# Attention with scores computed keys by queries, maxima as extra rows of the product, sums over keys on GpSimd

## The chip, the cores and the metric

The kernel runs on one core of a Trainium2 chip. The metric is the device time of one execution in microseconds. TensorE is called PE here, VectorE DVE, ScalarE ACT, GpSimd POOL, and the queue that starts most transfers SP.

## The reference

One layer of a diffusion backbone over 1024 latent tokens and 256 context tokens, model width 1024. A combined projection feeds a long convolution (512 channels) and an attention; both go through one output projection with a gated residual; an expert-choice mixture of 16 experts follows. The change lies in the attention:

```python
def attend(q, k_all, v_all):
    s = jnp.einsum("bqgrd,bkgd->bgrqk", q, k_all, preferred_element_type=F32) * (HEAD_DIM ** -0.5)
    p = jax.nn.softmax(s, axis=-1).astype(v_all.dtype)
    return jnp.einsum("bgrqk,bkgd->bqgrd", p, v_all)
```

There are 8 query heads of width 64 over 2 key heads, 1024 queries, and 1280 keys (1024 latent, 256 of the context). Everything is float32. The long convolution's last part is an inverse transform by products with cosine and sine tables, and a mixing of its classes for each of 4 groups of 128 channels.

## The kernel before

The program is written by hand for each engine; engines meet only at semaphores. Its stages follow one another: filters and modulation, the query, key and value projection, the convolution's projection and forward transform, the inverse transform, the attention, the output projection with the router, and the experts, whose weights stream through a ring of 13 buffers and take the last 1500 us of the span.

Exact products in float32 are made from the fast type fp32r: a number is kept as a high part and a low part. Keys are transposed into kT_hi (the high parts twice, rows 0 to 63 and 64 to 127) and kT_lo; queries into qT, whose rows 0 to 63 are high parts and 64 to 127 low parts. So one product with kT_hi adds high and low queries by high keys, and one with kT_lo adds the low keys.

Attention goes over 4 pairs r of heads (head r of each key head, hh = 0 or 1), and in each over 16 steps s: a step is one head hh, one tile of 128 queries, all 1280 keys. `scores` (L1000 on) makes queries by keys in three PSUM banks, with two sets of three banks in turn. DVE takes the negated maximum of each query (L1835). ACT takes the exponential with that bias and sums it (L1397). DVE inverts the 128 sums (L1839), POOL multiplies all 1280 columns by them (L789). Four steps later (LAG) PE transposes the probabilities, ten tiles of 128x128 through banks 6 and 7 (L1026), and ACT (L1408) and DVE (L1830) copy them to probT. After eight steps `values` (L1010) multiplies the value rows with probT, and DVE copies the result into mix_at (L1844). I call these eight steps, 512 queries of two heads, a unit; there are 8 units.

The order is written out: `schedule` gives the rounds of transposes of each step, `over_pairs` runs the first pair, a loop of two pairs, the last pair, and a tail. The next pair's queries are split inside a pair: ACT writes high parts (`high_q`, after step 8), DVE low parts (`low_q`, L1791, after step 9), and PE transposes them in four rounds (L990) which ACT copies to qT (L1381).

Ahead of it stands the inverse transform: for each channel group PE fills four banks (L974, L980), ACT copies them to zs (L1370), and DVE mixes them (L1806 to L1818) into mix_hy. Attention's first scores wait for the last group's zs, its queries, and DVE's mixing. Behind it, ACT and DVE split mix_at and the output weights wo into high and low parts (L1424, L1454, L1854, L1888) and PE projects (L311 to L313); all three wait until mix_at is complete. SP loads the first four tiles of wo when the inverse transform ends, the others when attention ends.

## Time and profile before

| | |
|---|---|
| times of the runs, us | 2447.82, 2450.42, 2452.09 (median 2450.42) |
| profiled execution, own time | 2444.95 us |
| its span | 2443.1 us |
| PE busy in the span | 2300.2 us (94%) |
| DVE, ACT, POOL busy | 1791.4 (73%), 1502.7 (62%), 327.3 us (13%) |
| POOL's multiplication of the probabilities, L789 | 64 instructions, 148.8 us |
| transposes of the probabilities, L1026 | 640 instructions, 95.5 us busy |
| maxima, L1835 | 64 instructions, 95.3 us |

The profile is of one execution. Matmuls are pipelined, so their busy times overlap and the distance between starts is the price of one. "Idle before" gives how long an engine did nothing ahead of an instruction and what released it.

### The profile page before, as it was taken

To read this page: it belongs to the slowest core of one execution; us is meant where nothing else is said; L and a number is where in the kernel's file an instruction comes from. 1 tells how busy PE (TensorE), PEld (TensorE's weight loads), DVE (VectorE), ACT (ScalarE), POOL (GpSimd) and SP (SyncE) were. 2 spreads that over 40 slices of the span, in tenths; PEclk is the share of its full clock that TensorE was granted. 3 is DMA by queue.
4 is the path that set the end of the run, shared out by engine and by line. 5 is a ranking of instruction groups with operands and counts; after the bars stand their busy time and mean duration, and the time that the engine had idled before them with its cause. 6 is when DMAs were issued, how large, how long until landed. Compare 5 with 4: busy or idle time off the path is not lost.

```text
span 2443.1 us, 28201 instructions
## 1 busy us (share of the span) xinstructions
PE 2300.2 (94%) x10814; PEld 1787.4 (73%) x10814; DVE 1791.4 (73%) x1545; ACT 1502.7 (62%) x1512; POOL 327.3 (13%) x205
## 2 busy tenths in 40 slices
PE   7998998979998957999999999999999999999998
PEld 4367884556665746888888888888888888888886
DVE  5256445365554458889889889898898898898895
ACT  2165210256664434768768768768778778777774
POOL 0037002146561000000000000000000000000000
PEclk9999999989999978999999999999999999999999
DMA  7864104010001356999999999999999999999994
GB/s 251 314 203 117 56 26 170 9 37 1 0 1 52 129 220 239 354 366 392 368 368 397 359 372 397 366 364 397 366 366 396 364 367 393 366 375 388 365 371 139
DMA packets 216954, 646.16 MB, mean 264 GB/s; under 512 B 17369, under 2 KB 46557, under 8 KB 216195
## 3 DMA queue, kind: packets, MB, share of 16 engines
q1 hardware_dynamic: 210058, 622.86, 68.6%
q0 software_dynamic: 5888, 20.97, 3.1%
q8 instruction: 79, 1.29, 0.2%
q10 hardware_dynamic: 888, 0.70, 0.1%
q14 instruction: 41, 0.33, 0.0%
HBM read 615.12 MB, written 20.97 MB: 260 GB/s over the span
## 4 chain that ended last, share of the span: by engine, by line
PE 66%; issue 14%; POOL 6%; DVE 5%; ACT 5%; POOLq 2%; DMA 1%; DVEq 0%; ACTq 0%; SPq 0%
PE psum L311 19%; PE psum L313 19%; PE psum L312 19%; POOL prob L789 5%; PE psum L225 3%; ACT hring L1487 2%; DVE lring L1954 1%; PE psum L1158 1%; ACT xf L1467 1%; PE psum L236 1%; DVE hidT_lo L1974 1%; POOL rtmp L758 1%; ACT hidT_hi L1499 1%; POOLq L751 1%; POOLq L760 1%
## 5 line engine op out<-in xcount | busy, mean ns | idle before, releaser
L1954 DVE TENSOR_TENSOR lring<-wring,hring 128x2048 fp32r<-128x2048 f32 (+1 forms) x544 | 1143.8, 2130 | 164.1 <-ACT hring L1487 162.3
L1487 ACT ACTIVATE hring<-wring 128x2048 fp32r<-128x2048 f32 (+1 forms) x544 | 967.9, 1792 | 320.9 <-PE psum L313 304.0
L311 PE MATMUL psum<-hring,xe_hi 128*128 128x512 f32 (+1 forms) x1408 | 548.0, 389 | 3.3 <-ACT xf L1467 3.3
L313 PE MATMUL psum<-hring,xe_lo 128*128 128x512 f32 (+1 forms) x1408 | 542.9, 386 | 0.0
L312 PE MATMUL psum<-lring,xe_hi 128*128 128x512 f32 (+1 forms) x1408 | 542.0, 385 | 0.0
L311 PEld LDWEIGHTS psum<-hring,xe_hi 128*128 128x128 f32 x1408 | 264.4, 188 | 55.3 <-issue 3.7
L313 PEld LDWEIGHTS psum<-hring,xe_lo 128*128 128x128 f32 x1408 | 264.2, 188 | 51.8
L312 PEld LDWEIGHTS psum<-lring,xe_hi 128*128 128x128 f32 x1408 | 264.5, 188 | 49.0
L311 PE MATMUL psum<-hring,hidT_hi 128*128 128x512 f32 x672 | 263.4, 392 | 5.3 <-DVE hidT_lo L1974 5.3
L313 PE MATMUL psum<-hring,hidT_lo 128*128 128x512 f32 x672 | 261.6, 389 | 0.0
L312 PE MATMUL psum<-lring,hidT_hi 128*128 128x512 f32 x672 | 261.5, 389 | 0.0
L808 POOL DMA_INDIRECT out<-yb,slot_i x16 | 52.1, 3258 | 1418.2 <-DVE yb L1984 1418.2
L789 POOL TENSOR_TENSOR prob<-prob,prcp 128x1280 f32<-128x1280 f32 x64 | 148.8, 2338 | 108.5 <-DVE prcp L1839 107.5
L311 PEld LDWEIGHTS psum<-hring,hidT_hi 128*128 128x128 f32 x672 | 126.1, 188 | 35.0 <-DVE hidT_lo L1974 9.3
L313 PEld LDWEIGHTS psum<-hring,hidT_lo 128*128 128x128 f32 x672 | 126.1, 188 | 26.5
L312 PEld LDWEIGHTS psum<-lring,hidT_hi 128*128 128x128 f32 x672 | 126.1, 188 | 25.7
L1408 ACT ACTIVATE probT<-psum 128x512 f32<-128x512 f32 x128 | 70.7, 595 | 79.3 <-PE psum L1026 79.3
L1026 PE MATMUL psum<-ident,prob 128*128 128x128 f32 x640 | 95.5, 277 | 16.0 <-DVE probT L1830 7.7
L1835 DVE TENSOR_REDUCE nmax<-psum 128x1 f32<-128x1280 f32 x64 | 95.3, 1490 | 20.6 <-PE psum L1004 20.5
L1026 PEld LDWEIGHTS psum<-ident,prob 128*128 128x128 f32 x640 | 72.7, 141 | 38.0 <-ACT probT L1408 15.0
L1003 PE MATMUL psum<-kT_hi,qT 128*128 128x512 f32 (+1 forms) x192 | 82.9, 432 | 5.8 <-ACT prob L1397 5.1
L1397 ACT ACTIVATE prob<-psum,nmax 128x1280 f32<-128x1280 f32 x64 | 85.2, 1331 | 1.0
(302 smaller groups left out, 2798.5 us busy)
## 6 DMA issues: line engine op xcount, KB each, us to landing
wring<-in_w_down SPq DMA_DIRECT2D x160, 1024.0 KB, 7.5
wring<-in_w_gate SPq DMA_DIRECT2D x128, 1024.0 KB, 9.1
wring<-in_w_up SPq DMA_DIRECT2D x128, 1024.0 KB, 9.0
wring<-in_w_gate SPq DMA_DIRECT2D x128, 352.0 KB, 4.0
wring<-in_w_up SPq DMA_DIRECT2D x128, 352.0 KB, 5.7
wmod<-in_w_mod SPq DMA_DIRECT2D x24, 1024.0 KB, 7.1
wring<-in_w_down SPq DMA_DIRECT2D x16, 512.0 KB, 7.8
wh<-in_w_in SPq DMA_DIRECT2D x12, 512.0 KB, 4.0
```

Of the source, the lines that this page charges most:

```text
L225: last = pe.matmul(psum[:, :], fm[:, j, c:c + P], src[:, w, j * HYW:(j + 1) * HYW], start=(n == 0), stop=(n == len(mm) - 1))
L311: pe.matmul(ps, hi, w_hi, start=first, stop=False)
L312: pe.matmul(ps, hi, w_lo, start=False, stop=False)
L313: return pe.matmul(ps, lo, w_hi, start=False, stop=last)
L789: pool.tensor_tensor(prob[:, m, :], prob[:, m, :], prcp[:, m:m + 1].to_broadcast([P, KT * P]), ALU.mult).then_inc(S["pn_ok"], 1)
L1003: pe.matmul(ps, q, kT_hi[:, hh, a * P:z * P], start=True, stop=False)
L1026: last = pe.transpose(bank[6 + k % 2][:, (kt - a) * P:(kt - a + 1) * P], prob[:, b % 4, kt * P:(kt + 1) * P], ident[:, :])
L1397: act.activation(prob[:, e % 4, :], psum[:, SET * (e % 2):SET * (e % 2) + KT * P], ACT.Exp, bias=nmax[:, e % 4:e % 4 + 1], accum_out=psums ...
L1408: last = act.activation(probT[:, b // 4 % 2, a:z, (b % 4) * P:(b % 4 + 1) * P], bank[6 + k % 2][:, 0:(z - a) * P].rearrange("p (a b) -> p ...
L1487: last = act.activation(hring[u % RH][:, 0:c], wring[u % RW][:, 0:c], ACT.Copy)
L1835: v.tensor_reduce(nmax[:, s % 4:s % 4 + 1], psum[:, SET * (s % 2):SET * (s % 2) + KT * P], AX.X, ALU.max, negate=True).then_inc(S["mx_ok"], 1)
L1954: last = v.tensor_tensor(l[:, 0:c], w[:, 0:c], hi[:, 0:c].bitcast(fp32), ALU.subtract)
```

## The change

Scores are made keys by queries. A unit u is again 512 queries of two heads, but its ten steps kt go over tiles of 128 keys: `turned_scores` has the key tile as the stationary side and all 512 queries moving, and its result, after the exponential, is already the form that `values` needs. No transposes of probabilities, no copies of them, and no multiplication by the inverse sums remain.

The exponential needs each query's maximum, which now runs along columns. So PE makes the scores of the next unit queries by keys as well, with the high keys alone, in banks 0 to 2, one tile of 128 queries in each of the steps 0 to 7 (`scores`); DVE takes the negated maxima (`maximum`); PE turns four of them into four rows (`maxima_rows`); and DVE multiplies these rows with a pattern of ones in blocks (blk, a new input of 4 x 512) into rows 64 to 67 of a second query tile qm (`maximum_rows`), whose rows 0 to 63 are a copy of qT's (`query_rows`). The same rows of kT_lo hold ones. The second product of the turned scores reads rows 0 to 67 and so subtracts the maximum.

POOL adds the ten exponentials of each head into acc; PE adds over the partitions with a product of ones (`denominators`, two products a unit, after step 1 of the next unit); DVE takes the reciprocal of 128 x 512 sums and multiplies the values with it (`divide`, queued behind maximum 1). probT is a ring of four key tiles. Loops over pairs are gone; all is written out.

The first four query transposes (units 0 and 1) move into the inverse transform of the last channel group; that group's mixing on DVE moves into unit 0, a quarter after every second maximum. Ahead of unit 0 all eight scores for its maxima are made, in both sets of banks, with five products of the identity behind each. The tiles wo, qs and qT change place, and two sets of semaphores are shared with the ring of expert weights.

```diff
@@ tiles @@
-    qs = at("qs", [P, 2, TT, 2, HD], 56, fp32r)
-    qT = at("qT", [P, 2, SEQ], 64, fp32r)
-    prob = at("prob", [P, 4, KT * P], 159)
-    probT = at("probT", [P, 2, KT, 512], 179)
-    nmax = at("nmax", [P, 4], 219)
-    psums = at("psums", [P, 4], 219.125)
-    prcp = at("prcp", [P, 4], 219.25)
-    names3 = """kshi_ok kslo_ok kT_ps kT_ok qshi_ok qslo_ok s_ps mx_ok p_ok rs_ok pn_ok t_ps te_ok td_ok
-        pv_ps pve_ok at_free""".split()
+    qs = at("qs", [P, 2, TT, 2, HD], 139, fp32r)
+    qT = [at(f"qT{i}", [P, 2, 512], 147 + 4 * i, fp32r) for i in range(3)]
+    qm = [at(f"qm{i}", [P, 2, 512], kb, fp32r) for i, kb in enumerate((159, 163, 210))]
+    PR = 4
+    probT = at("probT", [P, PR, 2, 512], 182)
+    acc = at("acc", [P, 2, 2, 512], 198)
+    blk = at("blk", [P, 4, P], 206)
+    rden = at("rden", [P, 512], 208)
+    nmax = at("nmax", [P, 2, 2, 4], 222)
...
@@ sync @@
+        sp.dma_start(blk[HD:HD + 4, :, :], t["blk"].rearrange("r (a b) -> r a b", b=P)).then_inc(S["blk_in"], 16)
...
@@ gpsimd @@
-        with pool.Fori(0, NPAIR * STEPS // 4) as g:
-            for m in range(4):
-                pool.wait_ge(S["rs_ok"], g * 4 + m + 1)
-                pool.tensor_tensor(prob[:, m, :], prob[:, m, :], prcp[:, m:m + 1].to_broadcast([P, KT * P]),
-                                   ALU.mult).then_inc(S["pn_ok"], 1)
+        for u in range(NU):
+            if u >= 2:
+                pool.wait_ge(S["den_ps"], u - 1)
+            for kt in range(1, KT):
+                for hh in (0, 1):
+                    pool.wait_ge(S["ex_ok"], tile_of(u, kt, hh) + 1)
+                    total, now = acc[:, u % 2, hh, :], probT[:, (u * KT + kt) % PR, hh, :]
+                    so_far = probT[:, u * KT % PR, hh, :] if kt == 1 else total
+                    last = pool.tensor_tensor(total, so_far, now, ALU.add)
+                last.then_inc(S["sum_ok"], 1)
+                pool.drain()
...
@@ tensor @@
+        def query_transposes(u, hh, ps):
+            pe.wait_ge(S["qslo_ok"], u // 2 * 2 + hh + 1)
+            if u >= 2:
+                pe.wait_ge(S["qT_ok"], 2 * u + hh)
+                need(pe, "nm_ok", 2 * u - 2)
+                need(pe, "mix_ok", u - 2)
+            for j in range(4):
+                last = pe.transpose(ps[:, j * P:(j + 1) * P],
+                                    qs[:, hh, 4 * (u % 2) + j, :, :].rearrange("p a b -> p (a b)").bitcast(fp32),
+                                    ident[:, :])
+            last.then_inc(S["qT_ps"], 1)
...
+                if c == HC - 1 and k2 == 2:
+                    pe.wait_ge(S["z_ok"], HC - 1)
+                    for q in range(4):
+                        query_transposes(q // 2, q % 2, bank[q])
...
+        def scores(u, s, first):
+            hh, qt = s // 4, s % 4
+            if s % 4 == 0:
+                pe.wait_ge(S["qT_ok"], 2 * u + hh + 1)
+            for ps, (a, z) in zip(range(first, first + 3), THIRDS):
+                last = pe.matmul(bank[ps][:, 0:(z - a) * P], qT[u % 3][:, hh, qt * P:(qt + 1) * P],
+                                 kT_hi[:, hh, a * P:z * P], start=True, stop=True)
+            last.then_inc(S["s_ps"], 1)
+        def maxima_rows(u, hh):
+            pe.wait_ge(S["mx_ok"], 8 * u + 4 * hh + 4)
+            need(pe, "nm_ok", 2 * u + hh)
+            need(pe, "mix_ok", u - 1)
+            pe.wait_ge(S["qT_ok"], min(2 * u + 4, 2 * NU))
+            pe.matmul(bank[7][HD:HD + 4, 0:P], nmax[:, u % 2, hh, :], ident[:, :], start=True, stop=True
+                      ).then_inc(S["nm_ps"], 1)
+        def turned_scores(u, kt, hh):
+            n = tile_of(u, kt, hh)
+            if kt == 0:
+                pe.wait_ge(S["nm_ok"], 2 * u + hh + 1)
+            need(pe, "ex_ok", n - 1)
+            ks = slice(kt * P, (kt + 1) * P)
+            pe.matmul(bank[3 + hh][:, :], kT_hi[:, hh, ks], qT[u % 3][:, hh, :], start=True, stop=False)
+            pe.matmul(bank[3 + hh][:, :], kT_lo[0:KROWS, hh, ks], qm[u % 3][0:KROWS, hh, :], start=False, stop=True
+                      ).then_inc(S["st_ps"], 1)
+        def values(u, kt):
+            if kt == 0:
+                need(pe, "mix_ok", u - 1)
+            for hh in (0, 1):
+                pe.wait_ge(S["ex_ok"], tile_of(u, kt, hh) + 1)
+                last = pe.matmul(bank[5 + u % 2][hh * HD:(hh + 1) * HD, :], v_all[:, kt, hh * HD:(hh + 1) * HD],
+                                 probT[:, (u * KT + kt) % PR, hh, :], start=(kt == 0), stop=(kt == KT - 1))
+            last.then_inc(S["pv_ps"], 1)
+        def denominators(u):
+            pe.wait_ge(S["sum_ok"], (u + 1) * (KT - 1))
+            need(pe, "nm_ok", min(2 * u + 4, 2 * NU))
+            need(pe, "mix_ok", u)
+            for hh in (0, 1):
+                last = pe.matmul(bank[7][hh * HD:(hh + 1) * HD, :], ones[:, 0:HD], acc[:, u % 2, hh, :], start=True, stop=True)
+            last.then_inc(S["den_ps"], 1)
+        pe.wait_ge(S["kone_ok"], 1)
+        pe.wait_ge(S["qT_ok"], 4)
+        for s in range(8):
+            if s == 1:
+                pe.wait_ge(S["z_ok"], HC)
+            need(pe, "mx_ok", s - 1)
+            scores(0, s, 3 * (s % 2))
+            if s >= 1:
+                for _ in range(5):
+                    pe.matmul(bank[6][:, 0:P], ident[:, :], ident[:, :], start=True, stop=True)
+            if s == 5:
+                maxima_rows(0, 0)
+        maxima_rows(0, 1)
+        for u in range(NU):
+            ahead = u + 1 < NU
             for kt in range(KT):
                 for hh in (0, 1):
+                    turned_scores(u, kt, hh)
+                if ahead and kt < 8:
+                    pe.wait_ge(S["mx_ok"], 8 * (u + 1) + kt)
+                    scores(u + 1, kt, 0)
+                if kt > 0:
+                    values(u, kt - 1)
+                elif u > 0:
+                    values(u - 1, KT - 1)
+                if kt == 1 and u > 0:
+                    denominators(u - 1)
+                if kt in (3, 5) and u + 2 < NU:
+                    query_transposes(u + 2, kt // 4, bank[7])
+                if kt == 7 and ahead:
+                    maxima_rows(u + 1, 0)
+                if kt == 9 and ahead:
+                    maxima_rows(u + 1, 1)
+        values(NU - 1, KT - 1)
+        denominators(NU - 1)
+        pe.wait_ge(S["mix_ok"], NU)
...
@@ scalar @@
+        high_q(0)
         for c in range(HC):
+            if c == HC - 1:
+                for q in range(4):
+                    queries_out(q // 2, q % 2, bank[q])
...
+        high_q(1)
+        for u in range(NU):
+            for kt in range(KT):
+                for hh in (0, 1):
+                    g = u * KT + kt
+                    act.wait_ge(S["st_ps"], tile_of(u, kt, hh) + 1)
+                    if g >= PR:
+                        act.wait_ge(S["pv_ps"], g - PR + 1)
+                        act.wait_ge(S["sum_ok"], summed(g - PR))
+                    act.activation(probT[:, g % PR, hh, :], bank[3 + hh][:, :], ACT.Exp).then_inc(S["ex_ok"], 1)
+                if kt in (4, 6) and u + 2 < NU:
+                    queries_out(u + 2, kt // 6, bank[7])
+            if u % 2 == 1 and u + 3 < NU:
+                high_q((u + 3) // 2)
+        act.wait_ge(S["mix_ok"], NU)
...
@@ vector @@
+        v.tensor_copy(kT_lo[HD:KROWS, :, :].rearrange("p a b -> p (a b)"),
+                      ones[HD:KROWS, 0:1].to_broadcast([KROWS - HD, NKV * KT * P])).then_inc(S["kone_ok"], 1)
...
+        for c in range(HC - 1):
+            for stage in range(4):
+                mix_channels(c, stage)
+            if c == 0:
+                low_q(0)
+        def maximum(u, s, first):
+            hh, qt = s // 4, s % 4
+            v.wait_ge(S["s_ps"], 8 * u + s + 1)
+            v.tensor_reduce(nmax[:, u % 2, hh, qt:qt + 1], psum[:, first * 512:first * 512 + KT * P], AX.X, ALU.max,
+                            negate=True).then_inc(S["mx_ok"], 1)
+        def query_rows(u, hh):
+            v.wait_ge(S["qT_ok"], 2 * u + hh + 1)
+            v.tensor_copy(qm[u % 3][0:HD, hh, :], qT[u % 3][0:HD, hh, :].bitcast(fp32))
+        def maximum_rows(u, hh):
+            v.wait_ge(S["nm_ps"], 2 * u + hh + 1)
+            v.tensor_tensor(qm[u % 3][HD:KROWS, hh, :].rearrange("p (a b) -> p a b", b=P),
+                            bank[7][HD:KROWS, 0:P].unsqueeze(1).to_broadcast([KROWS - HD, 4, P]), blk[HD:KROWS, :, :],
+                            ALU.mult).then_inc(S["nm_ok"], 1)
+        def divide(u):
+            v.wait_ge(S["den_ps"], u + 1)
+            v.reciprocal(rden[:, :], bank[7][:, :])
+            v.tensor_tensor(mix_at[:, u // 2, u % 2 * 512:(u % 2 + 1) * 512], bank[5 + u % 2][:, :], rden[:, :], ALU.mult
+                            ).then_inc(S["mix_ok"], 1)
+        v.wait_ge(S["blk_in"], 16)
+        for s in range(8):
+            maximum(0, s, 3 * (s % 2))
+            if s in (3, 4):
+                query_rows(0, s - 3)
+            if s == 5:
+                maximum_rows(0, 0)
+        maximum_rows(0, 1)
+        low_q(1)
+        for u in range(NU):
+            for s in range(8):
+                if u + 1 < NU:
+                    maximum(u + 1, s, 0)
+                    if s in (4, 5):
+                        query_rows(u + 1, s - 4)
+                if u == 0 and s % 2 == 0:
+                    mix_channels(HC - 1, s // 2)
+                if u > 0 and s == 1:
+                    divide(u - 1)
+                if s == 7 and u + 1 < NU:
+                    maximum_rows(u + 1, 0)
+                    maximum_rows(u + 1, 1)
+            if u % 2 == 1 and u + 3 < NU:
+                low_q((u + 3) // 2)
+        divide(NU - 1)
...
```

## Rows read from the trace of the kernel before

**Rows 1.** Busy time by stretch, two units: length, each engine's busy us, granted clock, DMA.

```profile
541.64:571.90 30.26, 29.29 (x181) 20.79 (x181) 16.44 (x26) 20.26 (x35) 18.47 (x9) 1.00 0.00 1
571.90:606.10 34.20, 30.38 (x174) 20.75 (x176) 19.05 (x28) 21.02 (x36) 19.66 (x9) 0.95 0.00 1
```

**Rows 2.** Groups by form, the maxima: count, busy us, mean ns, idle before.

```profile
L1835 DVE TENSOR_REDUCE nmax<-psum 128x1 f32<-128x1280 f32 x64 | 95.3, 1490 | 20.6 <-PE psum L1004 20.5
```

**Rows 3.** Timeline: start us, length us, engine, line, operation, idle before and releaser.

```profile
541.64 8.80 PE L1010 MATMUL psum<-probT,v_all 128*64 128x512 f32 x40 [0.90 <-ACT prob L1397]
...
561.39 0.29 PE L1004 MATMUL psum<-kT_lo,qT 128*128 128x256 f32 x1
...
561.72 1.49 DVE L1835 TENSOR_REDUCE nmax<-psum 128x1 f32<-128x1280 f32 x1 [0.29 <-PE psum L1004]
...
601.89 0.41 DVE L1830 COPY probT<-psum 128x256 f32<-128x256 f32 x1
...
602.36 1.12 PE L1026 MATMUL psum<-ident,prob 128*128 128x128 f32 x4 [2.56 <-DVE probT L1830]
...
783.04 0.39 PE L313 MATMUL psum<-wo_hi,ms_lo 128*128 128x512 f32 x1
783.26 0.39 PE L311 MATMUL psum<-wo_hi,ms_hi 128*128 128x512 f32 x1
```

**Rows 4.** Groups by form on DVE, reciprocals of 1, 11, 4 columns and a product.

```profile
L1869 DVE TENSOR_TENSOR gmix<-psum,gate_b 128x512 f32<-128x512 f32 x16 | 10.3, 683 | 10.1 <-PE psum L313 10.1
L1839 DVE RECIPROCAL prcp<-psums 128x1 f32<-128x1 f32 x64 | 9.8, 153 | 2.3 <-ACT prob L1397 2.3
...
L1695 DVE RECIPROCAL qst<-qst 128x11 f32<-128x11 f32 x7 | 1.6, 228 | 2.0 <-ACT qst L1320 2.0
...
L1615 DVE RECIPROCAL invn<-psum 128x4 f32<-128x4 f32 x1 | 0.2, 171 | 0.0
```

**Rows 5.** POOL's elementwise work: one group by form, then the timeline.

```profile
L749 POOL TENSOR_TENSOR qn<-qn,head_g 128x512 f32<-128x512 f32 x8 | 13.4, 1676 | 17.9 <-DVE qn L1703 17.9
...
187.99 0.87 POOL L761 TENSOR_TENSOR qk_all<-rtmp 128x320 f32 x1 [0.24 <-issue]
...
427.45 1.26 POOL L772 TENSOR_TENSOR yspec<-prod 128x512 f32<-128x512 f32 x1 [4.38 <-DVE prod L1776]
...
428.67 1.27 POOL L773 TENSOR_TENSOR yspec<-prod 128x512 f32<-128x512 f32 x1
...
441.02 3.96 DVE L1780 TENSOR_TENSOR ks_lo<-qk_all,ks_hi 128x1280 fp32r<-128x1280 f32 x2
...
441.18 2.44 POOL L772 TENSOR_TENSOR yspec<-prod 128x512 f32<-128x512 f32 x1 [4.38 <-DVE prod L1776]
```

**Rows 6.** The low halves of queries, then stretches around idles of PE.

```profile
598.57 3.40 DVE L1791 TENSOR_TENSOR qs<-qk_all,qs 128x512 fp32r<-128x512 f32 x2
...
602.30:606.10 3.80, 3.74 (x14) 3.09 (x16) 1.98 (x5) 1.91 (x3) 2.25 (x1) 0.55 0.00 0
536.15:541.64 5.49, 2.04 (x13) 1.65 (x13) 5.21 (x6) 2.73 (x6) 3.06 (x2) 1.00 0.00 0
942.10:948.70 6.60, 3.38 (x15) 2.81 (x16) 2.45 (x4) 6.44 (x12) 0.96 (x1) 1.00 0.30 82
```

**Rows 7.** Timeline at both ends of attention, and a channel group's mixing.

```profile
487.00 2.10 DVE L1806 TENSOR_TENSOR ztmp<-zs 128x256 f32<-128x256 f32 x6 [4.87 <-ACT zs L1370]
...
492.87 1.28 DVE L1818 SCALAR_TENSOR_TENSOR mix_hy<-ysum,invn,x_all 128x1024 f32<-128x1024 f32 x1
...
496.93 2.06 ACT L1370 ACTIVATE zs<-psum 128x512 f32<-128x512 f32 x4 [9.96 <-PE psum L980]
...
500.38 1.94 PE L990 MATMUL psum<-ident,qs 128*128 128x128 f32 x8 [3.48 <-DVE qs L1791]
...
765.96 0.69 DVE L1844 COPY mix_at<-psum 128x512 f32<-128x512 f32 x1 [8.99 <-PE psum L1010]
```

**Rows 8.** Transfers by issue: KB each, median us from issue to landing.

```profile
ident<-in_ident SPq DMA_DIRECT2D x1, 64.0 KB, 2.8
```

260 lines of the change are left out of this document (44 added, 216 removed).

## The prediction

> **What bounds the kernel now.** I read the page's slices first, to see that PE is busy in nearly all of them and that the attention lies between 496 and 766 us; then the busy times by stretch, the groups by form inside it, and the timeline at the seams. The reader is to see that attention is a ring of small waits and not one full engine: a unit (half of a pair: 512 queries of two heads) takes 30.3 us where nothing disturbs it and 34.2 us where the low halves of the next queries are made, with PE busy 29.3 and 30.4, DVE 16 to 19, ACT 20 to 21, GpSimd 18 to 20 [rows 1]. In the longer unit two DVE subtractions take 3.40 us, PE idles 2.56 us behind them, and the granted clock is then 0.55, nearly the lower of the two levels (1.2 and 2.4 GHz) [rows 3, 6]. So any change that takes PE work out gains only until DVE or GpSimd takes the place. Nothing behind attention can hide the end of it: mix_at's last copy at 765.96 releases the split of the projection's operand [rows 7], and the rest of the kernel follows.
>
> **The prices.** PE: 512 columns of fp32r cost 0.225 us (two starts 0.22 apart), 256 columns half, the value products of a unit 8.8 (so 0.86 per key tile) [rows 3]; a transpose 0.12, the keep-alive product 0.23 (8 and two passes of 128 columns at the same rate, an estimate). Hand-over PE to DVE: the last 256-column product starts at 561.39, the reduction at 561.72, 0.33 later; DVE to PE: a copy ends at 602.30, PE starts at 602.36, 0.06 [rows 3]. DVE: one maximum 1.49 [rows 2].
>
> **What goes and what comes, by unit.** PE before: 80 transposes of probabilities, 8 x 2 x 1280 columns of scores, values 8.8. PE after: turned scores 10 x 4 x 0.225 = 9.0 (the same products, keys as rows), scores for the maxima with the high keys alone 8 x 0.57 = 4.6, values 8.6, one sum over partitions (four passes, two at a time, as a key tile of values) 0.86, query transposes 0.94, two small products that turn the maxima 0.3: 24.3 us. ACT: 20 exponentials of 512 PSUM columns; no row has that form, and four copies of this size take 2.06 with overlapping starts [rows 7], so 0.52 to 0.6 each: 12.0, plus 1.8 for queries, 13.8, half of the unit. It would have to be 1.3 us each to bind. DVE: 8 x 1.49, two copies of 64x512 (0.4 each, an estimate from a copy of 0.41 for 256 PSUM columns, at most 0.7), two products with the block pattern 0.69 each, as one of 128x512 from PSUM [rows 4], and the division. GpSimd: 18 additions of 128x512 and 9 drains.
>
> **The division.** No reciprocal of 512 columns is in the trace. Lower bound: an ordinary op of 512 PSUM columns, 0.68. But reciprocals of 1, 4 and 11 columns take 153, 171 and 228 ns [rows 4]: from 4 to 11 that is 8.1 ns a column, so 512 would be 0.228 + 501 x 0.0081 = 4.3 us (3.9 by the slope from 1 to 11). I take 4.3. It is queued in DVE at step 1 of each unit, behind maximum 1 and ahead of maximum 2, and scores have one set of banks, so PE's scores 3 wait for maximum 2.
>
> **GpSimd's additions.** Two SBUF inputs of 512: 1.26 and 1.27 us, starts 1.22 apart, when DVE is quiet; 2.44 when DVE subtracts with two SBUF inputs; a drain costs 0.2 (gap 0.24); another form of 512 averages 1.68 beside a busy DVE [rows 5]. I take 1.22 + 1.26 + 0.18 = 2.66 for a key tile, 9 x 2.66 = 23.9 a unit. The Trainium skill (GPSIMD Engine Reference, Specifications) says the SBUF interfaces are contended by DVE instructions with two SBUF inputs or in a two-port mode. The rows agree for the first kind; by the rule, the maxima, which read PSUM, would leave the additions alone, and that makes the slow rival below less likely.
>
> **A steady unit, from the start of scores 1 (t = 0).** Values to 1.43, denominators to 2.29. DVE: reciprocal 2.55 to 6.85, drain, product 0.69 to 7.6, maximum 2 to 9.1. Meanwhile PE did turned scores 2, scores 2, values 1 and turned scores 3 up to 5.5 and waits to 9.15: 3.7 us lost, an idle of about 3.5. Scores 3 to scores 4: 0.57 + 0.86 + 0.47 + 0.90 = 2.80; a step without transposes 2.33, the same as the loop of one maximum (0.45 + 0.33 + 1.49 + 0.06 = 2.33, so both are full). Scores 5 at 14.28, 6 at 17.08, 7 at 19.41. From there 0.57 + 0.86 + 0.15 + 0.90 + 0.86 + 0.90 + 0.86 + 0.15 = 5.25 to the second turning of maxima at 24.66; DVE's rows 0.26 + 0.69, hand-over 0.06, turned scores 0.45: scores 0 of the next unit at 26.1, scores 1 at 28.45. **A unit is 28.5 us** against 32.2 (mean of 30.3 and 34.2). GpSimd in it: key tile 4 arrives at 11.9, six tiles of 2.66 end at 27.9, before PE asks for the sums at 29.9: hidden, by 2 us. The low halves of queries come after units 1 and 3: 3.40 us [rows 6], of which 2.1 show.
>
> **The stage as a whole.** The last inverse transform ends at about 496.9 (its copies start at 496.93 [rows 7]); 16 query transposes now stand inside it: 498.8. What went behind it were a 3.48 us idle, 8 transposes and queries out [rows 7]. The second set of banks comes free at 501.1; the first maximum waits also for the block pattern (8 KB), first in SP's queue; the nearest row, 64 KB, landed in 2.8 us [rows 8], so 501.7, and every us more moves all that follows. Then steps of 0.57 + 5 x 0.23 = 1.75 from 503.3: scores 7 at 512.2, its maximum to 514.4, rows 515.6, scores 0 of unit 1 at 516.2. In unit 0 DVE also gets the last channel group's mixing in four pieces (before, from 487.00 to 494.15, 7.15 us [rows 7]) and low halves (1.4, GpSimd idle). Following its queue (maximum 0 ends 518.4, maximum 2 524.4, 4 530.4, 6 536.4, 7 539.2) PE's next scores 0 is at about 543.1; the mixing has two SBUF inputs and meets GpSimd, for which I add 3 (0 to 7, by the stretch of rows 5): 546.1. Six units of 28.45, plus 2 x 2.1, less 0.8 for the transposes that unit 6 lacks: 720.2. The last unit has no scores ahead, so GpSimd's pace shows: it begins at 722.9 and ends at 746.8, denominators and hand-over 747.9, reciprocal 752.2, product 753.0. Before it is 766.65. **Gain 13.7 us.** The projection behind starts after an idle of PE in both. Own time of the profiled execution 2444.95 - 13.7 = 2431.3; the median of the runs shown, 2450.42, lies 5.5 above it, so I carry the ratio over: 2437.
>
> **Rivals.**
> *Clock.* PE idles 3.5 us in each of six units. After 2.56 us [rows 3] the clock was 0.55 for 3.8 us, which costs some 1.6; a stretch with 2.55 idle elsewhere, and one of 6.6 us with only 3.4 busy, stayed at 1.00 [rows 6]; after 3.48 eight transposes took 1.94, twice their 0.94 [rows 7]. So rows go both ways at this length. If every stall does it, 6 x 1.6 = 9.6: 2441 on the profile's scale, 2446 as a median, no change to speak of. The Trainium skill (TensorE: Matmul & The Clock Gate, "HAM oscillation") tells, in my words, of kernels whose recurring gaps between bursts of products put the array back to the lower clock each time; that speaks for this rival, and only some of the idles here agree.
> *Cheap reciprocal.* At 0.69 the stall is gone (period 24.85): 6 x 3.6 + 3.6 = 25 more, 2412. For it: the one ordinary price; against it: the slope. The Trainium skill (VectorE: DVE Perf Modes, "First, the fixed hardware budget") has the reciprocal iterate with a repeat count of 8, which agrees with the slope and takes chance from this rival.
> *GpSimd becomes the bound (slower).* Denominators wait in PE's queue ahead of everything of step 2, so a late sum stops PE. With p for a key tile the unit is 10.5 + 6p once that passes 28.45, that is p over 3.0; the last unit grows by 9(p - 2.66). The sum 6(6p - 17.95) + 9(p - 2.66) passes the gain of 13.7 plus 5 at p = 3.34, an addition of 1.57 us. At 1.68 and 0.2 for the drain, p = 3.56: 28.6 - 13.7 = 14.9 slower, 2465. For it: 1.68 and 2.44 beside a busy DVE [rows 5]; against: DVE here reads PSUM nearly all the time.
> *The code does not do what it says.* Unlikely; the edits remove every transpose of probabilities.
>
> **Chances.** Forecast 0.45; clock 0.20; GpSimd bound 0.15; cheap reciprocal 0.10; several smaller misses either way 0.10. Range 2408 to 2464: from just under the cheap reciprocal to just under the GpSimd case. A measurement of this kernel tells about 0.2%, 5 us, from no change. Faster: 0.42 of the forecast, the 0.10, 0.04 of the clock case, 0.03 of the rest: 0.59. Same: 0.03 + 0.15 + 0.04 = 0.22. Slower: 0.19.
>
> **What would show it.** In the profile after: RECIPROCAL of 128x512 at 4.3 us; PE idle of 3.5 us once a unit ahead of the scores of the maxima, released by DVE's maximum; units of 28.5 us; additions of 1.25 us on GpSimd and no wait of the denominators for them; ACT under half busy; the last mix_at product to about 753; granted clock 1.00 in the units. An addition over 1.6, clock under 0.95 in the units, or a reciprocal near 0.7 would make it wrong, each on the side told above. The stages before 484 and after the attention should keep their lengths.

## The result, and the profile after

The changed kernel takes **2462.94 us** (median, 2460.04 to 2466.53) where the kernel before, run beside it, takes 2451.18 (2447.82 to 2453.1): a ratio of **1.005, 95% interval 1.0037 to 1.0063**. It is slower by 12 us; the forecast was 14 us faster. The span of the profiled execution grew from 2443.1 to 2458.8 us. The page's busy times hide this:

```profile
PE 2310.6 (94%) x10436; PEld 1748.2 (71%) x10436; DVE 1816.0 (74%) x1458; ACT 1437.4 (58%) x1416; POOL 360.7 (15%) x285
```

TensorE issues 378 products fewer and is busy 10 us longer. The last product into mix_at, 765.96 us before [rows 7], stands at 778.36, so most of the loss lies in the attention stage. About 1.2 us of it came from upstream, and 3.3 are added downstream, where the traces of the kernels below, with the same code there, lie anywhere from 1677.2 to 1683.2 us (1676.5 before, 1679.8 changed); how much of the 3.3 belongs to the change is open.

Stretches of the changed kernel (length, then busy us of PE, PEld, DVE, ACT and POOL, granted clock, DMA), as [rows 1] of before: the first unit (its end taken at the first reciprocal), the second, a quiet one, one with the clock down, the last.

```profile
516.00:562.60 46.60, 38.70 (x138) 19.11 (x138) 31.95 (x35) 14.44 (x26) 25.98 (x20) 0.85 0.00 1
562.60:595.80 33.20, 30.70 (x121) 15.22 (x121) 21.29 (x16) 13.09 (x24) 22.79 (x19) 0.95 0.00 0
595.80:626.80 31.00, 28.94 (x121) 14.43 (x122) 19.19 (x15) 11.94 (x22) 22.27 (x18) 1.00 0.00 1
...
658.50:691.10 32.60, 30.55 (x121) 15.14 (x122) 19.21 (x15) 11.95 (x22) 22.28 (x18) 0.95 0.00 1
751.10:779.00 27.90, 19.23 (x72) 7.49 (x72) 8.05 (x4) 8.68 (x16) 20.94 (x17) 0.92 0.00 1
```

No unit is at 28.5 us. The quiet one takes 31.0, with TensorE busy 28.9 of it: before, a unit took 30.26 or 34.20 with 29.3 and 30.4 busy [rows 1]. The engine from which the change was to lift work, TensorE, is as full as it was. GpSimd, at 22.3, binds no unit but the last.

Timeline of the changed kernel, a plain step on PE (no query transposes in it), from 604.81 on, with the stall ahead of scores 3 above it (start, length, idle before and who ended it), and the division on DVE; the lines of before beside which it is read are [rows 3, 4]:

```profile
601.59 0.85 PE L953 MATMUL psum<-kT_hi,qT 128*128 128x512 f32 x3 [1.94 <-DVE nmax L1787]
...
604.81 0.75 PE L953 MATMUL psum<-kT_hi,qT 128*128 128x512 f32 x3
605.49 1.08 PE L983 MATMUL psum<-probT,v_all 128*64 128x512 f32 x4
606.50 0.50 PE L973 MATMUL psum<-qT,kT_hi 128*128 128x512 f32 x1
606.84 0.40 PE L974 MATMUL psum<-qm,kT_lo 68*128 68x512 f32 x1
...
607.55 0.63 PE L953 MATMUL psum<-kT_hi,qT 128*128 128x512 f32 x2
...
626.80 3.36 DVE L1804 RECIPROCAL rden<-psum 128x512 f32<-128x512 f32 x1 [0.39 <-PE psum L993]
```

From 604.81 to 607.55 is a step: 2.74 us, where 2.33 was forecast, and no idle is shown in it. Read the starts, not the lengths: from the scores to the values 0.68 (forecast 0.565), the values 1.01 (0.86), the first product behind them 0.34 instead of 0.225. The three streams left out start 0.23 to 0.24 apart. The stall is 1.94, not 3.5, and the reciprocal 3.36, not 4.3.

The first unit, timeline of the changed kernel, DVE and PE:

```profile
519.10 5.11 DVE L1762 TENSOR_TENSOR ztmp<-zs 128x256 f32<-128x256 f32 x6
525.82 1.44 PE L953 MATMUL psum<-kT_hi,qT 128*128 128x512 f32 x3 [3.60 <-DVE nmax L1787]
538.04 1.49 DVE L1770 TENSOR_TENSOR ysum<-ysum,ztmp 128x256 f32<-128x256 f32 x1
544.00 1.44 PE L953 MATMUL psum<-kT_hi,qT 128*128 128x512 f32 x3 [3.41 <-DVE nmax L1787]
```

The six mixing operations that took 2.10 us before [rows 7] take 5.11 beside GpSimd's additions, TensorE stands still for 3.60 us, and its next three scores take 1.44 us instead of 0.75: the granted clock is 0.50 there, the lower of the clock's two levels. Between scores 0 of unit 1 (516.90; forecast 516.2) and the next scores 0 (557.18) lie 40.3 us, forecast 29.9.

The end, timeline of the changed kernel, GpSimd, PE and DVE:

```profile
768.46 2.48 POOL L732 TENSOR_TENSOR acc<-acc,probT 128x512 f32<-128x512 f32 x2 [0.16 <-issue]
771.10 2.48 POOL L732 TENSOR_TENSOR acc<-acc,probT 128x512 f32<-128x512 f32 x2 [0.16 <-issue]
773.63 1.25 PE L993 MATMUL psum<-acc,ones 128*64 128x512 f32 x4 [4.55 <-POOL acc L732]
774.92 3.36 DVE L1804 RECIPROCAL rden<-psum 128x512 f32<-128x512 f32 x1 [19.70 <-PE psum L993]
```

In the last unit GpSimd's key tile of 2.64 to 2.67 us is the pace, and TensorE waits 4.55 us for the sums.

### The profile page after: what moved, and what is told of

The parts are those of the page before. It is cut to its first block, busy times and chain, and to the rows that moved or that the text cites. A ratio compares the mean times of both kernels' runs of the same rounds, so it can differ in the third digit from the quotient of the medians.

```text
span 2458.8 us, 27107 instructions
## 1 busy us (share of the span) xinstructions
PE 2310.6 (94%) x10436; PEld 1748.2 (71%) x10436; DVE 1816.0 (74%) x1458; ACT 1437.4 (58%) x1416; POOL 360.7 (15%) x285
## 3 DMA queue, kind: packets, MB, share of 16 engines
q8 instruction: 79, 1.29, 0.2%
## 4 chain that ended last, share of the span: by engine, by line
PE 75%; DVE 8%; issue 6%; ACT 5%; DMA 2%; POOLq 2%; POOL 1%; DVEq 0%; ACTq 0%; SPq 0%
PE psum L312 19%; PE psum L314 19%; PE psum L313 19%; PE psum L226 3%; PE psum L983 3%; ACT hring L1445 2%; PE psum L942 2%; PE psum L973 2%; PE psum L953 1%; DVE lring L1939 1%; PE psum L974 1%; DVE rden L1804 1%; PE psum L1130 1%; ACT xf L1425 1%; DVE nmax L1787 1%
## 5 line engine op out<-in xcount | busy, mean ns | idle before, releaser
L312 PE MATMUL psum<-hring,hidT_hi 128*128 128x512 f32 x672 | 264.1, 393 | 5.5 <-DVE hidT_lo L1959 5.5
L314 PE MATMUL psum<-hring,hidT_lo 128*128 128x512 f32 x672 | 262.3, 390 | 0.0
L313 PE MATMUL psum<-lring,hidT_hi 128*128 128x512 f32 x672 | 262.3, 390 | 0.0
L1371 ACT ACTIVATE probT<-psum 128x512 f32<-128x512 f32 x160 | 88.1, 595 | 167.6 <-PE psum L974 167.4
L732 POOL TENSOR_TENSOR acc<-acc,probT 128x512 f32<-128x512 f32 x128 | 161.4, 1281 | 55.7 <-ACT probT L1371 55.0
L312 PEld LDWEIGHTS psum<-hring,hidT_hi 128*128 128x128 f32 x672 | 126.5, 188 | 35.3 <-DVE hidT_lo L1959 9.5
L1787 DVE TENSOR_REDUCE nmax<-psum 128x1 f32<-128x1280 f32 x64 | 95.4, 1491 | 59.3 <-PE psum L953 52.3
L983 PE MATMUL psum<-probT,v_all 128*64 128x512 f32 x320 | 89.2, 637 | 0.0
L312 PE MATMUL psum<-hT_hi,wh_hi 128*128 128x512 f32 x192 | 75.8, 395 | 4.9 <-DVE wh_lo L1629 4.9
L313 PE MATMUL psum<-hT_lo,wh_hi 128*128 128x512 f32 x192 | 75.5, 393 | 0.0
L314 PE MATMUL psum<-hT_hi,wh_lo 128*128 128x512 f32 x192 | 75.4, 393 | 0.0
```

What stands on the lines that cost most here:

```text
L312: pe.matmul(ps, hi, w_hi, start=first, stop=False)
L313: pe.matmul(ps, hi, w_lo, start=False, stop=False)
L314: return pe.matmul(ps, lo, w_hi, start=False, stop=last)
L732: last = pool.tensor_tensor(total, so_far, now, ALU.add)
L983: last = pe.matmul(bank[5 + u % 2][hh * HD:(hh + 1) * HD, :], v_all[:, kt, hh * HD:(hh + 1) * HD], probT[:, (u * KT + kt) % PR, hh, :], st ...
L1371: act.activation(probT[:, g % PR, hh, :], bank[3 + hh][:, :], ACT.Exp).then_inc(S["ex_ok"], 1)
```

## The experiments

My theory from this profile was: (a) the first unit loses some 10 us to the mixing beside GpSimd's additions and to the clock behind the two stalls, (b) a step of TensorE pays some 0.4 us for changes between kinds of products, (c) the reciprocal costs a stall of 1.94 us in six units, (d) the last unit goes at GpSimd's pace. Stage times below are from the traces: from the start of scores 1 of unit 0 to the first product into mix_at (it holds the rest of the prologue and all of the first unit), then the periods between these products. "Stage" is from those scores to the last such product.

| kernel | ratio to before | to first product | periods, us | stage |
|---|---|---|---|---|
| changed | 1.0050 | 64.0 | 33.2 31.0 31.7 32.6 31.0 29.0 23.8 | 276.3 |
| mixing one stage per unit | 1.0031 | 55.7 | 36.9 31.0 32.3 32.5 30.9 29.0 24.3 | 272.6 |
| copy for reciprocal | 0.9966 | 59.3 | 29.5 28.8 29.5 28.8 28.8 26.8 24.5 | 255.9 |
| extra product by the values | 1.0079 | 62.3 | 34.3 32.5 32.8 32.5 34.1 32.2 24.8 | 285.6 |
| extra product between turned scores | 1.0058 | 62.0 | 32.8 32.8 32.8 34.4 34.4 30.9 24.5 | 284.5 |
| no waits at the values | 1.0059 | 64.0 | 33.3 31.0 31.7 32.6 31.0 29.0 23.7 | 276.1 |
| short product first | 1.0054 | 62.0 | 33.2 32.5 31.7 30.9 30.9 30.6 24.6 | 276.5 |
| reciprocal in four | 0.9974 | 70.6 | 29.3 29.1 29.3 29.1 29.1 18.8 23.8 | 259.2 |
| mixing spread singly | 1.0004 | 51.3 | 31.7 31.0 31.7 32.5 31.0 29.0 24.0 | 262.3 |
| weights of 128 for values | 1.0144 | 60.5 | 36.4 36.4 36.4 36.4 36.4 34.4 24.1 | 301.1 |
| additions of 16 columns | 0.9982 | 52.4 | 32.4 32.5 32.4 32.5 32.4 30.5 18.9 | 264.1 |
| narrow extra product | 1.0127 | 64.3 | 35.3 35.3 35.3 35.3 35.3 33.4 23.8 | 298.1 |
| all three together | 0.9922 | 60.2 | 29.9 29.2 29.3 29.1 29.1 27.2 11.0 | 245.1 |

(In the two kernels with the reciprocal in four, the product stands behind maximum 5, some 10 us later in a unit; the last two periods show that shift. The column to the first product lies between 60.5 and 64.3 us in kernels whose first unit is the changed one's, or nearly, so differences of 2 us in it say nothing; the copy's 59.3 holds a division that is 2.67 us shorter.)

### The mixing moved, one stage per unit

```
-                if u == 0 and s % 2 == 0:
-                    mix_channels(HC - 1, s // 2)
...
                     maximum_rows(u + 1, 0)
+                    if u < 4:
+                        mix_channels(HC - 1, u)
                     maximum_rows(u + 1, 1)
```

> The last channel block's mixing leaves the first unit: its four stages run one per unit in units 0 to 3, on VectorE between the two multiplications that prepare the next unit's maxima, where VectorE sat idle 3.7 us per unit in the changed kernel. Theory (the first unit took 40.5 us instead of 31 because the mixing, 5.1 + 3 x 1.5 us beside GpSimd's additions, held the maxima back, TensorE idled 3.4 to 3.6 us twice and its granted clock fell): the first unit shrinks to 31 to 33 us, the later ones stay, the kernel gains 7 to 10 us over the changed one, 2453 to 2456 us, about equal to the kernel before. Rival (the first unit is long because of the granted clock that the prologue leaves behind, whatever VectorE does): it stays at 38 us or more and the gain is under 3 us.

Ratio 1.0031 (1.0021 to 1.0042) against 1.0050 of the changed kernel: 5 us, between the two expectations. The time to the first product fell by 8.3 us, so the mixing is what made the first unit long; the next unit took 3.6 more, and I had sized the gap wrong. Timeline of this kernel, DVE and PE:

```profile
540.47 6.42 DVE L1762 TENSOR_TENSOR ztmp<-zs 128x256 f32<-128x256 f32 x6
547.71 0.50 PE L973 MATMUL psum<-qT,kT_hi 128*128 128x512 f32 x1 [2.96 <-DVE qm L1798]
549.09 1.97 PE L983 MATMUL psum<-probT,v_all 128*64 128x512 f32 x4
```

Six operations take 6.42 us here, more than the 3.7 us of the gap; TensorE waits 2.96 us for the second rows and then gives 1.97 instead of 1.08 us to the values. The same happens with the next stage in the second unit, where TensorE waits 2.96 us again.

### The reciprocal left out

```
-            v.reciprocal(rden[:, :], bank[7][:, :])
+            v.tensor_copy(rden[:, :], bank[7][:, :])
```

> The inversion of the denominators is left out: a copy of 128x512 out of PSUM (estimate 0.7 us, from the product beside it) stands in its place. Theory (scores 3 wait for the reciprocal, 1.94 us per unit in six units, and the last unit ends with 3.36 us of it): the stall ahead of scores 3 vanishes, units of 31.0 us become 29.1, the kernel gains 6 x 1.9 + 2.7 = 14 us, up to 17 if the half clock of 666 to 671 us goes too; 2446 to 2449 us. Rival (VectorE's cadence is covered and the next wait takes the place, GpSimd's additions at 23 us per unit or the exponentials): under 5 us.

Ratio 0.9966 (0.9954 to 0.9979): 20.6 us by the ratios, 20.4 of the stage. That is 3.6 us over the upper end of 17, and the table shows why: not only do quiet units go from 31.0 to 28.8, those of 33.2 and 32.6, which the clock had lengthened, do too. The rival (another wait takes the place) falls. So the reciprocal is worth 2.2 us a unit, 2.67 at the end, and the clock behind its stall.

### An extra product, beside the values or between turned scores

```
             ks = slice(kt * P, (kt + 1) * P)
+            if hh == 0:          # the second kernel: hh == 1
+                pe.matmul(bank[3 + hh][:, 0:P], ident[:, :], ident[:, :], start=True, stop=True)
             pe.matmul(bank[3 + hh][:, :], kT_hi[:, hh, ks], qT[u % 3][:, hh, :], start=True, stop=False)
```

> One more fp32 product (identity by identity, 128 columns, its result overwritten) stands ahead of the turned scores of head 0, so right behind the fp32 values: no new change between fp32 and fp32r products. Keep-alive products of this form took 0.18 to 0.2 us each in a row, so 80 of them add 14 to 16 us, less what falls into the stall ahead of scores 3 (up to 0.4 us in each of six units): +12 to +16 us over the changed kernel, 2475 to 2479 us, in every theory. It is the base for the next run.

> The same extra product, now ahead of the turned scores of head 1, so between two fp32r products: two new changes of kind per key tile. Theory (the plain step of TensorE takes 2.74 us instead of the forecast 2.33 because each change between fp32r and fp32 products costs 0.1 to 0.2 us): 0.25 to 0.4 us more per key tile than the run beside it, 80 x that = +20 to +32 us over it. Rival (the extra 0.4 us of a step belongs to the semaphore waits or to the exponentials' pace, not to the change of kind): the two runs agree within 3 us.

Ratios 1.0079 (1.0058 to 1.0101) and 1.0058 (1.0041 to 1.0074): 7 and 2 us over the changed kernel, too coarse to read; the stages grew by 9.3 and 8.2. The undisturbed units tell more: 32.5 beside the values, 32.8 between turned scores, against 31.0. That is 0.155 and 0.18 us per key tile, a difference of 0.03 where (b) wanted 0.25 to 0.4. **The change between fp32r and fp32 is not what a step pays for**: the price per step, 0.4 us, does not come back when two more such changes are put in. Both costs were also under the 12 to 16 us expected of the first, since part fell into the stall (now 1.51 and 1.48 us) and the last unit has GpSimd's pace. The PE timeline, first beside the values, then between turned scores:

```profile
638.41 0.49 PE L974 MATMUL psum<-ident 128*128 128x128 f32 x2
638.65 0.48 PE L975 MATMUL psum<-qT,kT_hi 128*128 128x512 f32 x1
638.97 0.39 PE L976 MATMUL psum<-qm,kT_lo 68*128 68x512 f32 x1
```

```profile
638.24 0.40 PE L976 MATMUL psum<-qm,kT_lo 68*128 68x512 f32 x1
638.48 0.39 PE L974 MATMUL psum<-ident 128*128 128x128 f32 x2
638.62 0.48 PE L975 MATMUL psum<-qT,kT_hi 128*128 128x512 f32 x1
638.93 0.40 PE L976 MATMUL psum<-qm,kT_lo 68*128 68x512 f32 x1
```

Between fp32r products nothing is paid on entry (0.24 from 638.24, as for any stream of 512), and the extra product with the one behind it takes 0.14 + 0.31, which is 0.22 more than a stream: two passes of 128 columns, each a quarter of the 0.43 us that one of 512 takes with wide values (below), and nothing else. Beside the values it is 0.24 + 0.32 in place of the 0.34 there was, again 0.22. So a step grew by 0.22 in both, and the units by less, since the stall took some of it.

### The values' waits, and the order of the thirds

```
-                pe.wait_ge(S["ex_ok"], tile_of(u, kt, hh) + 1)
+                if (u, kt) == (NU - 1, KT - 1):
+                    pe.wait_ge(S["ex_ok"], tile_of(u, kt, hh) + 1)
```

> The two semaphore waits ahead of the two value products of a key tile are dropped; the turned scores ahead of them in the queue have already waited for the same exponentials, so nothing else changes. The look behind: an extra fp32 product between two fp32r ones cost no more than one beside the values (units of 32.8 and 32.5 us), so the change of kind is not the 0.4 us per step. Inside the step the two value products took 0.48 and 0.53 us from start to start where the kernel before had 0.44 in rows of twenty without waits. Theory A (a wait ahead of a product keeps its weight load from running ahead): the values fall to 0.9 us, 0.10 to 0.15 us per key tile, units 29.5 to 30 instead of 31.0, 8 to 12 us less in all, 2451 to 2455 us. Theory B (the price lies with the operands' kind or shape): units stay at 31.0 and the time within 1 us of the changed kernel.

Ratio 1.0059 (1.0042 to 1.0076), the quiet units 30.97 as before, the values 0.47 and 0.53: waits that are met already cost nothing. Theory A falls.

```
-            for ps, (a, z) in zip(range(first, first + 3), THIRDS):
+            for ps, (a, z) in ((first + 2, THIRDS[2]), (first, THIRDS[0]), (first + 1, THIRDS[1])):
```

> The three products of a score tile go in the order 256, 512, 512 columns instead of 512, 512, 256. In the changed kernel the values start 0.21 us after the 256-column product, where half of 0.235 us would be 0.12. Theory A (a stream of 256 columns is too short to cover the weight load of the product behind it, and the values' load is the longer one since fp32 weights are loaded twice): ahead of the values 0.235 us for 512 columns, the 256-column product now costs 0.12 to 0.15, 0.06 to 0.09 us less per step, 70 steps, 4 to 6 us in all. Theory B (the product costs 0.21 us wherever it stands, or the values' start does): within 1 us of the changed kernel.

Ratio 1.0054 (1.0037 to 1.0072), quiet units 30.94. The time is that of theory B; in the trace the short product takes 0.12 us in its new place, and the values start 0.33 behind the last product of 512 columns, whose stream is 0.235. So the price is not that a short stream fails to cover the values' weight load; about 0.09 us is paid on entering the values, whether 256 or 512 columns stand ahead.

### The width of the weights

What sets the values apart is that their weights have 64 columns (the rows say 128*64) and those of the products around them 128. Two kernels ask this, one from each side.

```
-                last = pe.matmul(bank[5 + u % 2][hh * HD:(hh + 1) * HD, :], v_all[:, kt, hh * HD:(hh + 1) * HD],
-                                 probT[...], start=(kt == 0), stop=(kt == KT - 1))
+                last = pe.matmul(bank[5 + u % 2][:, :], v_all[:, kt, :],
+                                 probT[...], start=(kt == 0 and hh == 0), stop=(kt == KT - 1 and hh == 1))
```

> Both heads' value products use all 128 columns of v as weights and accumulate into all 128 rows of the bank, so the values of the two heads are added up instead of kept apart; streams, waits and kinds of data stay. In the changed kernel the two value products take 0.48 and 0.53 us, the step's start into them costs 0.10 us more than a stream (0.33 behind 512 columns when the short product was put first) and the fp32r product behind them 0.34 instead of 0.235, 0.40 us over homogeneous prices per step. Theory W (the price is the change between a weight tile of 128 columns and one of 64): most of it goes, a plain step is 2.35 to 2.5 us instead of 2.74, units 27 to 29. Theory K (the price is the change between fp32r and fp32 products): the step stays within 0.05 us of 2.74.

```
+            if hh == 1:
+                pe.matmul(bank[3 + hh][HD:P, 0:P], ident[:, HD:P], ident[:, :], start=True, stop=True)
```

> As the run with an extra fp32 product between the two heads' turned scores, but with 64 columns of weights instead of 128 (the stream stays 128 columns). With 128 columns of weights it added 1.82 us to a unit of ten key tiles, 0.14 us for itself and 0.08 at the product behind it. Theory W (changing the width of the weight tile costs about 0.1 us each way): 0.1 to 0.2 us more per key tile than with the wide one, units 33.8 to 34.8 instead of 32.8. Theory K (the kind of data alone counts): units 32.8 within 0.2.

With wide values the whole is slower (1.0144, units of 36.4), which neither theory had. The reason is that products with 64 columns of weights go side by side, two at a time. In the changed kernel the four value passes start in pairs, at 605.49 and 605.97, 0.007 us apart within a pair, and the first two of their weight loads each carry a wait for exponentials, one for each head: it is a pass of head 0 and a pass of head 1 that run together, not the two passes of one product. With wide values the four passes follow one another, 0.43 us each, 1.71 in all. But the entry and the exit are free. The PE timeline of wide values, with the weight load (PEld) of the first of them, then of the narrow extra product, then PE and PEld of the changed kernel:

```profile
605.60 0.28 PE L953 MATMUL psum<-kT_hi,qT 128*128 128x256 f32 x1
605.60 0.30 PEld L983 LDWEIGHTS psum<-probT,v_all 128*128 128x128 f32 x2
605.72 1.02 PE L983 MATMUL psum<-probT,v_all 128*128 128x512 f32 x2
...
607.00 0.59 PE L983 MATMUL psum<-probT,v_all 128*128 128x512 f32 x1
...
607.67 0.39 PE L974 MATMUL psum<-qm,kT_lo 68*128 68x512 f32 x1
```

```profile
604.04 0.40 PE L976 MATMUL psum<-qm,kT_lo 68*128 68x512 f32 x1
604.37 0.19 PEld L974 LDWEIGHTS psum<-ident 128*64 128x64 f32 x2 [0.37 <-issue]
604.38 0.43 PE L974 MATMUL psum<-ident 128*64 128x128 f32 x2
604.74 0.50 PE L975 MATMUL psum<-qT,kT_hi 128*128 128x512 f32 x1
605.08 0.40 PE L976 MATMUL psum<-qm,kT_lo 68*128 68x512 f32 x1
606.28 0.85 PE L953 MATMUL psum<-kT_hi,qT 128*128 128x512 f32 x3 [0.80 <-DVE nmax L1789]
```

```profile
605.49 0.20 PEld L983 LDWEIGHTS psum<-probT,v_all 128*64 128x64 f32 x4 [0.25 <-issue]
605.97 0.60 PE L983 MATMUL psum<-probT,v_all 128*64 128x512 f32 x2
```

Wide: the values start 0.12 behind the start of the stream of 256 (0.21 in the changed kernel), and from the last pass to the second product behind it are 0.67 us, just 0.43 and 0.235. Narrow: the way into the extra product is 0.33 instead of 0.24, itself 0.36 instead of 0.14, and 0.34 instead of 0.31 behind it, about 0.35 us more per key tile than its wide twin. Its unit is 35.3 us, over the 33.8 to 34.8 expected and 2.5 over the twin's 32.8; less than ten times 0.35, in part because the stall shrank from 1.48 to 0.80. Theory W holds in what it says of entry and exit, from both sides, and has the size too low.

The weight loads show what happens at such a change. Between products of one width the load starts with the product before (605.60, where the wide values start at 605.72) and is hidden under its stream. Where the width changes, the weight loader idles (0.25 us at 605.49, 0.37 at 604.37) and the load starts only with its own product, on the way in and on the way out; this is so at all such changes in the steady units of these traces, with the semaphore waits and without them.

A step of the changed kernel then comes out as 2.33 + 0.14 on entry (0.09 until the values start, and 0.05 in their first passes, 0.48 instead of 0.43) + 0.20 on exit (0.52 instead of 0.43 from the second passes to the first product behind, and 0.34 instead of 0.235 in that one) + 0.07 (streams of 0.235 instead of 0.225) = 2.74, measured 2.74. Entry and exit together are 0.34, the same as for the narrow extra product.

### GpSimd's additions cut to 16 columns

```
-                    last = pool.tensor_tensor(total, so_far, now, ALU.add)
+                    last = pool.tensor_tensor(total[:, 0:16], so_far[:, 0:16], now[:, 0:16], ALU.add)
```

> GpSimd's additions work on 16 of the 512 columns, so the denominators are left out; its waits and semaphores stay. Theory: in the first unit the mixing takes what it took alone (six operations 2.1 us instead of 5.1, four 1.4 instead of 4), the two stalls of TensorE of 3.60 and 3.41 us fall below 1 us, the first unit is 31 to 33 us instead of 40.5; the units from the second on stay at 31.0 us since TensorE and the reciprocal bound them; the last unit is no longer paced by GpSimd, 19 to 21 us instead of 23.8. In all 13 to 17 us less than the changed kernel. Rival (the additions also slow VectorE's maxima or ScalarE in the steady units): those fall below 30.5 us too.

(acc is filled with ones once ahead of the stage.)

Ratio 0.9982 (0.9971 to 0.9993): 16.7 us under the changed kernel by the ratios, at the upper end of what was expected. The profiled execution, at 2448.31 one of the longer ones of this kernel, is 12.2 shorter in the stage: 11.6 in the time to the first product and 4.9 in the last period, less 4.3 that the periods between have grown. DVE of this kernel:

```profile
520.32 2.11 DVE L1764 TENSOR_TENSOR ztmp<-zs 128x256 f32<-128x256 f32 x6
533.06 0.41 DVE L1772 TENSOR_TENSOR ysum<-ysum,ztmp 128x256 f32<-128x256 f32 x1
```

2.11, as before the change [rows 7]: the stretching is GpSimd's doing, and the rival (steady units fall too) does not stand. The first unit, from scores 0 to scores 0, is 28.7 us instead of 40.3, less than the 31 to 33 expected. One thing I had not expected: every steady unit is 32.4 to 32.5 us, none 31.0. The granted clock is 0.94 or 0.95 in each of them; PE of this kernel behind the stall:

```profile
557.95 1.44 PE L955 MATMUL psum<-kT_hi,qT 128*128 128x512 f32 x3 [1.94 <-DVE nmax L1789]
559.31 1.98 PE L985 MATMUL psum<-probT,v_all 128*64 128x512 f32 x4
```

The same stall of 1.94 us is followed by half speed here (1.44 and 1.98) and by full speed (0.85, 1.08) at 601.59 in the changed kernel. What decides between them is open; it is not the kernel alone, as the eight executions of this one differ too, with a granted clock over the whole from 0.975 (the profiled one) to 0.979 and times from 2450.86 to 2441.28 us.

### The two repairs, and all together

The reciprocal in four pieces of 128 columns; the query transposes go from key tiles 3 and 5 to 6 and 7, since the pieces hold their bank, the first rows of maxima from key tile 7 to 8, and the casts (copies of qT to qm) behind maxima 6 and 7:

```
+        def invert(u, n):
+            v.wait_ge(S["den_ps"], u + 1)
+            v.reciprocal(rden[:, n * P:(n + 1) * P], bank[7][:, n * P:(n + 1) * P])
...
-                if u > 0 and s == 1:
+                if u > 0 and 1 <= s <= 4:
+                    invert(u - 1, s - 1)
+                if u > 0 and s == 5:
                     divide(u - 1)
```

> The whole computation, rearranged: the reciprocal of the denominators runs as four pieces of 128 columns, one behind each of the maxima 1 to 4 of a unit, its product behind maximum 5; the query transposes move to key tiles 6 and 7, the first rows of the maxima to key tile 8, the queries' casts behind maxima 6 and 7. Theory: a piece is 0.84 to 0.95 us, a maximum 1.49, together below TensorE's 2.74 us step, so the wait of 1.94 us ahead of scores 3 is gone in six units; units 29.0 instead of 31.0, and no clock lost behind the wait: 11 to 15 us less than the changed kernel, 2448 to 2452 us; the leaving out of the inversion had given 18.8 us in the trace, of which 2.7 at the very end stay here. Rival (four pieces cost so much more than one, or the late transposes and rows turn into a new wait at the unit's end): under 6 us.

Ratio 0.9974 (0.9962 to 0.9985), 2442.89 us, 18.6 under the changed kernel by the ratios: more than the 11 to 15 expected, since every unit is 29.1 or 29.3, the long ones included. DVE of this kernel:

```profile
626.15 0.95 DVE L1804 RECIPROCAL rden<-psum 128x128 f32<-128x128 f32 x1
627.48 1.49 DVE L1787 TENSOR_REDUCE nmax<-psum 128x1 f32<-128x1280 f32 x1 [0.37 <-PE psum L953]
628.88 0.95 DVE L1804 RECIPROCAL rden<-psum 128x128 f32<-128x128 f32 x1
```

Piece and maximum fit in a step of 2.74 with 0.37 us left, so DVE waits for PE and not PE for DVE. This kernel already beats the one before.

The mixing's 17 operations one at a time (the number is the operation's; key 8 is between the two rows):

```
+        MIX_AT = {(0, 0): (0,), (0, 1): (1,), (0, 2): (2,), (0, 3): (3,), (0, 6): (4,), (0, 8): (5, 6),
+                  (1, 6): (7,), (1, 8): (8, 9), (2, 6): (10,), (2, 8): (11, 12), (3, 6): (13,), (3, 8): (14, 15), (4, 8): (16,)}
...
+                for n in MIX_AT.get((u, s), ()):
+                    mix_one(n)
```

> The 17 operations of the last channel block's mixing are placed singly: in unit 0 one behind each of maxima 0 to 3 and 6, and at most two of them in VectorE's idle stretch between the two multiplications of the rows, there also in units 1 to 4. One took 1.07 us beside GpSimd's additions (6.42 for six), a stretch has 3.7 us and a step 1.25 us free. Theory (a stage of six, 6.4 us, is longer than any gap, so wherever it stands TensorE idles 3 us and its granted clock falls; single ones are hidden): unit 0 takes 31 to 33 us instead of 40.5, no gap of TensorE over 1 us ahead of the second reciprocal, 8 to 10 us less than the changed kernel. Rival (even single ones pile up, since each adds a drain and 1.1 to 1.5 us in a step with 1.25 us free): under 5 us.

Ratio 1.0004 (0.9995 to 1.0014), 2450.97 us, 11.3 under the changed kernel by the ratios, a little more than the 8 to 10 expected: the first product comes 12.7 us sooner, the first unit from scores 0 to scores 0 is 27.6 us, the largest wait of PE for DVE in it is 0.65 us, and the second unit, 31.7 for 33.2, is free of the lowered clock too. DVE of this kernel:

```profile
524.65 0.43 DVE L1794 TENSOR_TENSOR ztmp<-zs 128x256 f32<-128x256 f32 x1
...
527.20 0.82 DVE L1794 TENSOR_TENSOR ztmp<-zs 128x256 f32<-128x256 f32 x1
528.34 1.49 DVE L1815 TENSOR_REDUCE nmax<-psum 128x1 f32<-128x1280 f32 x1 [0.32 <-PE psum L953]
```

Then both, with some of the mixing's operations in other places than above (4 and 5 behind maxima 4 and 5, 6 and 7 between the rows, and so on), and head 1's additions of the last unit on DVE, for which PE's denominators and ACT's exponentials wait too:

```
-                for hh in (0, 1):
+                for hh in (0, 1) if u < NU - 1 else (0,):
                     pool.wait_ge(S["ex_ok"], tile_of(u, kt, hh) + 1)
...
+        def add_last(kt):
+            ...
+            v.tensor_tensor(total, so_far, now, ALU.add).then_inc(S["mx_ok"], 1)
```

> The whole computation with three rearrangements together: the reciprocal in four pieces behind maxima 1 to 4 with the later transposes (measured alone 18 us under the changed kernel by the ratios 0.9974 and 1.0050), the mixing's 17 operations placed singly (alone 11 us under it), and in the last unit the additions of head 1 on VectorE, which has no maxima there, while GpSimd keeps head 0's. Theory: the first two add up since they lie in different units (the first unit and the others), 2434 us; in the last unit GpSimd's key tile falls from 2.67 to about 1.3 us and the wait of 4.55 us ahead of the last denominators to about 1.5, 4 to 6 us more: 2427 to 2431 us, ratio 0.991 to 0.993 to the kernel before. Rival (the last unit is not paced by the additions but by TensorE's or the exponentials' step, or VectorE's additions beside GpSimd's take over 2 us): 2433 to 2436 us.

**2429.09 us, ratio 0.9922 (0.991 to 0.9935)**: by the ratios 31 us under the changed kernel and 19 under the one before, inside the 2427 to 2431 that was expected. The first two repairs overlap a little (29.9 in the second unit, and both had taken out the same lowered clock). Windows of this kernel, the first unit and a later one, and its last unit on GpSimd and DVE:

```profile
516.00:560.87 44.87, 43.38 (x180) 22.26 (x179) 35.10 (x33) 17.72 (x33) 34.92 (x28) 1.00 0.00 1
...
590.81:620.04 29.23, 28.39 (x120) 14.22 (x119) 21.84 (x20) 11.68 (x22) 22.37 (x19) 1.00 0.01 1
```

```profile
737.15 1.27 POOL L732 TENSOR_TENSOR acc<-acc,probT 128x512 f32<-128x512 f32 x1 [0.87 <-ACT probT L1375]
739.81 1.32 DVE L1850 TENSOR_TENSOR acc<-acc,probT 128x512 f32<-128x512 f32 x1 [0.83 <-ACT probT L1375]
742.34 3.39 DVE L1836 RECIPROCAL rden<-psum 128x128 f32<-128x128 f32 x4 [1.22 <-PE psum L995]
```

The clock is 1.00 throughout the stage, no idle of TensorE in the units is over 0.9 us, and the last two periods, 38.2 us, are 4.4 shorter than with GpSimd alone (42.6). Now TensorE is the bound: 28.4 busy of 29.2.

## Why the prediction was wrong, step by step

The time forecast, 2437, was 26 us under the 2463 measured, and the sign was wrong. The time lies 1 us inside the range of 2408 to 2464, but that end of the range was there for GpSimd as the bound, which did not occur: that it held is luck. On the trace's scale the last product was to end at 753.0 and ended at 779.05, 26 us late: 0.7 on reaching scores 0 of unit 1 (1.2 came from upstream), 10.4 in the first unit (40.3 for 29.9), 15.6 in the six steady ones (189.7 for 174.1), less 0.7 in the last.

- **The failed step: TensorE's prices in a steady unit.** "A step without transposes 2.33" was put together from rows of like products in a row: 0.225 for 512 columns and the values' 0.86 from a run of twenty [rows 3]. The run of twenty enters weights of 64 columns once in a unit; the changed kernel does it ten times, at 0.34 us for the way in and out, and its streams between are 0.235. The step was 2.74, with transposes 3.11 against 2.80. The kernel with the copy shows it alone: 28.8 us is a unit without the stall, and the forecast of the same thing, in the cheap-reciprocal rival, was 24.85. That is 3.9 us a unit, some 23 over six units; the reciprocal, cheaper than forecast, gave some 8 of it back (a stall that costs 2.2 a unit for the 3.6 of the forecast). What is left, 31.0 against 28.5 in a quiet unit, is with 15 us more than the whole gain of 13.7. The low halves of queries, forecast to show 2.1 us in two units, show 0.7 (31.7 against 31.0), which about pays for the two periods with the clock down.
- **Contention in the first unit: mis-sized.** The mechanism was there and "I add 3 (0 to 7)"; with the additions cut short the first unit is 28.7 us, so beside them it cost 11.6, outside the bounds. Spreading the mixing gives it back too (12.7 to the first product). The part that was missing is the clock: stalls of 3.60 and 3.41 us, each followed by half speed, granted clock 0.83 from scores 0 to scores 0, and I priced the contention as length on DVE only.
- **The reciprocal: right in mechanism, 4.3 too high.** 3.36 us, inside the bounds of 0.68 and 4.3. From the 128- and 512-column forms, 0.95 and 3.36, a column costs 6.3 ns and the start 0.15, an estimate from two lengths; the slope from 4 to 11 columns gave 8.1. (The slope from 1 to 11 gives 4.0 us, not the 3.9 of the prediction; nothing hung on it.) The stall was placed rightly (ahead of scores 3, released by the maximum) but was 1.94: the reciprocal shorter by 0.9 and PE's steps longer meanwhile.
- **GpSimd: right.** A key tile 2.66 forecast, 2.64 to 2.67 measured; hidden in every unit (22.3 busy of 31.0), the pace of the last one, whose tail (wait, denominators, reciprocal) came near to what was told: 5.5 us from the end of the last addition to the end of the product, forecast 6.2.
- **ScalarE: right**, 0.595 us per exponential within 0.52 to 0.6, 12 us a unit, far from binding.
- **The prologue: right.** Scores 0 of unit 1 forecast at 516.2, measured 516.90; steps 1.70 for 1.75; block pattern 501.43 for 501.7.
- **The clock rival** is partly true, in addition to the forecast and not in its place: two of the six steady periods (33.2 and 32.6) run at 0.95 and are 1.5 us longer than their like (31.7 and 31.0). The Trainium skill (TensorE: Matmul & The Clock Gate, "HAM oscillation") tells of recurring gaps that put the array back to its lower level; in the run with short additions each of six stalls of 1.94 us agrees, in the changed kernel two of six.
- **The slower rival** had a time close to the measured one, 2465, for a reason that did not occur: additions took 1.27 to 1.28 us, not 1.68, and no unit but the last waited for them. Its number being near says nothing for it.

## What to carry to other kernels

Price a step from rows that have the same neighbours, not from a run of like products: here seams of 0.34 us in all between weights of 128 and of 64 columns, ten times a unit, ate a gain that was real in columns. When work is put beside another engine's work that stretches it (here the mixing beside GpSimd's additions), price it with what waits for it, and spread it in pieces shorter than the slack of a step (in pieces of up to 5 us the mixing cost 11.6 us, the same operations singly nothing that shows). A long operation in a queue that feeds the bound engine is worth cutting before the stall it makes is accepted: four reciprocals of 0.95 us in place of one of 3.36 turned a kernel that was 0.5% slower into one 0.26% faster.

## What the runs showed of the hardware

- Going from weights of 128 columns to weights of 64 and back cost TensorE 0.34 us for both ways, in the values and in the narrow extra product alike. The weight load there started with its own product, where between equal widths it started with the product before. Changing between fp32r and fp32 at one width costs nothing that these rows show.
- A pass of an fp32 product of 512 columns takes 0.43 us. Two products with 64 columns of weights each, whose results lie in rows 0 to 63 and 64 to 127, run side by side (starts 0.007 us apart in the changed kernel); the two passes of one product do not, as the narrow extra product, which has no partner, shows (0.16 us apart).
- Vector operations with two SBUF inputs of 256 columns, 0.35 to 0.43 us alone, took 0.82 to 1.50 us where they met GpSimd's additions, while a pair of GpSimd's additions went from 2.51 to between 2.66 and 2.95 us: VectorE pays most of it. Of the six that took 5.11 us together, three kept their 0.41 and three took 1.29 to 1.49, so an operation is held once and not slowed throughout. A copy of 64x512 within SBUF (`query_rows`) goes from 0.41 to 1.00. The maxima, which read PSUM, have a median of 1.49 in every kernel's trace.
- The reciprocal costs 0.95 us for 128 and 3.36 us for 512 columns of fp32 out of PSUM.
- Waits that are already met ahead of a product cost nothing that the trace shows (periods of 30.97 with and without).
- What a stall does to the clock isn't told by its length alone. In the changed kernel's first unit and its variants' each one of 2.36 to 3.63 us was followed by half speed, but before the change one of 2.55 was not [rows 6]; of those of 1.94 two in six were in the changed kernel, one in six with the mixing spread and all six with short additions, of those of 1.48, with the extra product between turned scores, two in six. These counts are of one execution each, and executions of one kernel differ in their granted clock (0.975 to 0.979 with short additions). No kernel held the stall and changed only what lies around it, so this stays open. Without stalls, in the kernel with all three repairs, the clock stayed at 1.00.
